# Two transformer blocks on one core: reordering the end of the first block's attention, one product for the convolution's mean, and key copies placed earlier

## The chip, the core and the metric

The kernel runs on one NeuronCore of one Trainium2 chip. Its engines run at the same time and meet only through semaphores: TensorE (PE) for matrix products and transposes, VectorE (DVE) and ScalarE (ACT) for elementwise work, GpSimd (POOL), and SyncE (SP), which issues nearly all DMAs. The metric is the device time of one execution in microseconds (us); less is better. The kernel before takes 1967.19 us, the median of 3 runs (1966.86 to 1967.93).

## The reference

512 tokens of width 1024 go through one block of a first kind and two layers of a second kind. Cut to what matters here:

```python
# first block: pooling branch and stick-breaking attention side by side
proj = h @ w_in                      # u_pool (512) and q, k, v of 8 heads of 64
y_pool = multiscale_pool(u_pool, w_pool_mix, pool_scale) @ w_br_pool
z = (q @ k.T) * scale                # per head, strictly causal
log_1mb = where(mask, log_sigmoid(-z), 0)
tail = reverse_cumsum(log_1mb) - log_1mb
attn = where(mask, exp(log_sigmoid(z) + tail), 0)
y_sb = (attn @ v) @ w_br_sb
gates = sigmoid(h @ w_gate + b_gate)
merged = gates_a * y_pool + gates_b * y_sb ; x = x + rmsnorm(merged @ w_out)
x = x + rmsnorm(square(relu(rmsnorm(x) @ w_up)) @ w_down)

# each of the two layers of the second block
y_attn = latent attention, 8 heads, softmax over 512 keys
u = a * sigmoid(gt) ; u = depthwise_conv(u, 31 taps) + bias
mu = mean(u over 512 channels) ; u = silu(layernorm(u))
x = x + concat(y_attn, u) @ w_o
x = x + (silu(zg) * zv) @ w_down     # after a 3-tap convolution
```

## The kernel before

Everything is kept transposed: 128 channels on the partitions, 512 tokens along the free axis, so a tile is 128x512. A product of fp32 accuracy is made of three products of rounded parts: each operand is split into a high part (ACT rounds it) and a low part (DVE subtracts). `mm3` issues the three matmuls, at lines 2124, 2125 and 2126. Weights come by DMA in chunks of 128x512 through a ring of four slots, each used in this order: SP loads `w_raw`, ACT makes `w_hi` (`split1`, line 809; `split2`, line 1112), DVE makes `w_lo` (`split_lo`, recorded at line 1394 as all `tensor_tensor` are), PE uses it. The load of chunk n waits for the low part of chunk n-4. The two sets of PSUM banks are `bank_a` and `bank_b`, four banks each.

The order on each engine is written out by hand; no scheduler moves anything. An engine executes its queue in that order, so an instruction that waits holds all that stand behind it.

**First block.** 64 chunks (numbers 0 to 63) of the input and gate projections, `fill(n)`, 12 matmuls each, are interleaved with 32 steps of attention (`STEPS`; a step is one head and one block of 128 keys). `STEP_CHUNKS` says how many chunks stand in each step. Step g of PE is: its chunks, `scores(g+1)`, `log_sums(g)` (line 2258, products with a triangular matrix that add the log terms to the scores), `values(g-1)`. Between `scores` and `log_sums` ACT computes a softplus in three activations (lines 935, 937, 939), DVE two more operations, ACT rounds (line 946), DVE makes the low part. Between `log_sums` and `values` ACT takes the exponential (line 942), DVE masks, ACT rounds (line 952), DVE makes the low part. `ended_in(g)` names the projections that a step completes; ACT moves them out of PSUM (`put_out`), the last gate projection among them.

After the last step stand, on PE: chunk 63, `values(31)`, the pooling mix (chunk 64, `N_MIX`, four `mm3` on `pool_hi` and `pool_lo`), 16 transposes of the raw input's first half into `bank_a` (line 2315; DVE copies them to `x_t[0:4]`, line 1629), and the output projection of the attention, chunks `N_SB0` to `N_SB0+3`, each four `mm3` into `bank_a`, one for each tile of `o_hi` and `o_lo`. Small transposes of parameter rows (lines 2326 to 2330) stand ahead of the third of them. ACT copies each head's result out of PSUM with `head_out` and rounds it at line 977.

**Second block.** Both layers run the same lines. In a layer's attention PE interleaves 32 steps of softmax attention with projections (`beside`) and the taps of the convolution (`conv_taps`, line 2499). The four groups of 128 channels of the convolution are taken out by ACT with `base(j)` (line 1195). `copy_key(q, hd)` (line 1181) copies the shared rotary part of the key into the key buffers of pair parity q, two activations for each head. Step g has `scores2(g)`, the maximum on DVE (line 1985), the exponential on ACT (line 1252), the normalisation on DVE (lines 1976 and 1978), four transposes (line 2583) and a copy on ACT (line 1261), and the products with the values (line 2602). `scores2(g)` waits for the exponential of step g-2. In step 28 stands `conv_mean`, line 2628: four fp32 products of a matrix of ones with the four convolution tiles, summed in one bank.

## Time and profile before

| | us |
|---|---|
| median of 3 runs | 1967.19 |
| the profiled execution | 1966.88 |
| its span, first to last instruction | 1965.2 |
| PE busy | 1918.6 |
| DVE busy | 1098.3 |
| ACT busy | 919.1 |
| mean granted clock of PE, as a share of full | 0.993 |

The views used are the list of what each engine waited for, the timelines of single engines (start, duration, line, operation, output and inputs; in brackets the idle time before it and what ended it), the busy time and granted clock in chosen stretches, and the chain of work that ended last. Consecutive matmuls overlap in the records: one of 128x512 in fp32r is shown with 0.39 us and starts 0.23 us after the one before it, so lengths are taken from start to start.

### The profile page before, as it was taken

To read this page: it belongs to the slowest core of one execution; us is meant where nothing else is said; L and a number is where in the kernel's file an instruction comes from. 1 tells how busy PE (TensorE), PEld (TensorE's weight loads), DVE (VectorE), ACT (ScalarE), POOL (GpSimd) and SP (SyncE) were. 2 spreads that over 40 slices of the span, in tenths; PEclk is the share of its full clock that TensorE was granted. 3 is DMA by queue.
4 is the path that set the end of the run, shared out by engine and by line. 5 is a ranking of instruction groups with operands and counts; after the bars stand their busy time and mean duration, and the time that the engine had idled before them with its cause. 6 is when DMAs were issued, how large, how long until landed. Compare 5 with 4: busy or idle time off the path is not lost.

```text
span 1965.2 us, 27214 instructions
## 1 busy us (share of the span) xinstructions
PE 1918.6 (98%) x9157; PEld 1527.4 (78%) x9157; DVE 1098.3 (56%) x1862; ACT 919.1 (47%) x1662; POOL 93.1 (5%) x128
## 2 busy tenths in 40 slices
PE   8999989899999989999999999999999999999998
PEld 6878778688888867756888888888846788888887
DVE  4555456643343347646666666536646657666634
ACT  5656664444433334556544434434455654434433
POOL 2110000000000000010020000000020020000000
PEclk9999999899999999999999999999999999999999
DMA  4122212222222222531233333223441132333222
GB/s 142 56 74 69 67 65 97 70 97 96 96 97 96 97 85 72 112 75 38 70 92 97 91 102 99 99 96 91 109 91 38 42 98 87 98 102 97 92 97 103
DMA packets 169795, 171.38 MB, mean 87 GB/s; under 512 B 48662, under 2 KB 123372, under 8 KB 169708
## 3 DMA queue, kind: packets, MB, share of 16 engines
q1 hardware_dynamic: 169604, 170.21, 29.2%
q8 instruction: 52, 0.85, 0.2%
q14 instruction: 35, 0.29, 0.0%
q10 hardware_dynamic: 104, 0.03, 0.0%
HBM read 159.24 MB, written 2.10 MB: 82 GB/s over the span
## 4 chain that ended last, share of the span: by engine, by line
PE 90%; DVE 5%; ACT 2%; issue 1%; POOL 1%; DMA 1%; SPq 0%; DVEq 0%; ACTq 0%; POOLq 0%
PE bank_b L2124 15%; PE bank_b L2125 15%; PE bank_b L2126 15%; PE bank_a L2124 13%; PE bank_a L2125 12%; PE bank_a L2126 12%; PE bank_b L2499 2%; PE bank_a L2258 2%; PE bank_b L2602 1%; PE bank_a L2583 1%; DVE w_lo L1394 1%; DVE arena L1397 1%; DVE arena L1394 1%; PE bank_a L2499 1%; DVE x_t L1394 0%
## 5 line engine op out<-in xcount | busy, mean ns | idle before, releaser
L1394 DVE TENSOR_TENSOR w_lo<-w_raw,w_hi 128x512 fp32r<-128x512 f32 (+3 forms) x621 | 420.0, 688 | 597.9 <-ACT w_hi L1112 372.8
L1112 ACT ACTIVATE w_hi<-w_raw 128x512 fp32r<-128x512 f32 (+3 forms) x396 | 233.5, 599 | 442.4 <-PE bank_b L2126 225.1
L2124 PE MATMUL bank_b<-h_hi,w_hi 128*128 128x512 f32 x944 | 370.4, 392 | 0.5 <-DVE w_lo L1394 0.4
L2125 PE MATMUL bank_b<-h_lo,w_hi 128*128 128x512 f32 x944 | 367.6, 389 | 0.0
L2126 PE MATMUL bank_b<-h_hi,w_lo 128*128 128x512 f32 x944 | 367.6, 389 | 0.0
L809 ACT ACTIVATE w_hi<-w_raw 128x512 fp32r<-128x512 f32 x225 | 138.0, 628 | 240.9 <-PE bank_b L2126 125.2
L2124 PE MATMUL bank_a<-h_hi,w_hi 128*128 128x512 f32 x592 | 234.1, 396 | 15.2 <-DVE h_lo L1397 14.3
L2125 PE MATMUL bank_a<-h_lo,w_hi 128*128 128x512 f32 x592 | 232.6, 393 | 0.0
L2126 PE MATMUL bank_a<-h_hi,w_lo 128*128 128x512 f32 x592 | 232.3, 392 | 0.0
L2124 PEld LDWEIGHTS bank_b<-h_hi,w_hi 128*128 128x128 f32 x944 | 177.2, 188 | 39.0 <-DVE w_lo L1394 1.5
L2125 PEld LDWEIGHTS bank_b<-h_lo,w_hi 128*128 128x128 f32 x944 | 177.2, 188 | 37.2 <-issue 1.2
L2126 PEld LDWEIGHTS bank_b<-h_hi,w_lo 128*128 128x128 f32 x944 | 177.2, 188 | 36.9
L2124 PEld LDWEIGHTS bank_a<-h_hi,w_hi 128*128 128x128 f32 x592 | 112.5, 190 | 42.4 <-issue 16.3
L2124 PE MATMUL bank_b<-split,w_hi 128*128 128x512 f32 x348 | 139.2, 400 | 0.9 <-issue 0.9
L2126 PE MATMUL bank_b<-split,w_lo 128*128 128x512 f32 x348 | 135.6, 390 | 0.0
L2125 PE MATMUL bank_b<-split,w_hi 128*128 128x512 f32 x344 | 134.0, 389 | 0.0
L2125 PEld LDWEIGHTS bank_a<-h_lo,w_hi 128*128 128x128 f32 x592 | 112.5, 190 | 23.9 <-issue 0.5
L2126 PEld LDWEIGHTS bank_a<-h_hi,w_lo 128*128 128x128 f32 x592 | 112.4, 190 | 23.6
L2124 PE MATMUL bank_a<-split,w_hi 128*128 128x512 f32 x312 | 121.8, 390 | 3.3 <-DVE split L1394 3.3
L2126 PE MATMUL bank_a<-split,w_lo 128*128 128x512 f32 x312 | 121.4, 389 | 0.0
L2125 PE MATMUL bank_a<-split,w_hi 128*128 128x512 f32 x312 | 121.4, 389 | 0.0
L1397 DVE SCALAR_TENSOR_TENSOR arena<-arena,cols_all 128x512 f32<-128x512 f32 x176 | 120.3, 745 | 0.0
(280 smaller groups left out, 2565.4 us busy)
## 6 DMA issues: line engine op xcount, KB each, us to landing
w_raw<-in_w_up_dram SPq DMA_DIRECT2D x240, 256.0 KB, 3.1
w_raw<-in_w_down_dram SPq DMA_DIRECT2D x152, 256.0 KB, 2.5
arena<-arena SPq DMA_DIRECT2D x32, 270.0 KB, 3.9
w_raw<-in_w_in_dram SPq DMA_DIRECT2D x64, 128.0 KB, 2.3
w_raw<-in_w_gate_dram SPq DMA_DIRECT2D x32, 256.0 KB, 2.7
w_raw<-in_w_in_dram SPq DMA_DIRECT2D x32, 256.0 KB, 2.6
w_raw<-in_w_o_dram SPq DMA_DIRECT2D x32, 256.0 KB, 2.6
w_raw<-in_w_out_dram SPq DMA_DIRECT2D x16, 256.0 KB, 2.7
```

What stands on the lines that cost most here:

```text
L809: nc.scalar.activation(w_hi[:, s, :], w_raw[:, s, :], ACT.Copy).then_inc(w_round, 1)
L1112: nc.scalar.activation(w_hi[:, s, 0:c], w_raw[:, s, 0:c], ACT.Copy).then_inc(w_round, 1)
L1394: return nc.vector.tensor_tensor(out_, a, b, op)
L1397: return nc.vector.scalar_tensor_tensor(out=out_, in0=a, scalar=s, in1=b, op0=op0, op1=op1)
L2124: nc.tensor.matmul(out_, a_hi, b_hi, start=start, stop=False, skip_group_check=loose)
L2125: nc.tensor.matmul(out_, a_hi, b_lo, start=False, stop=False, skip_group_check=loose)
L2126: return nc.tensor.matmul(out_, a_lo, b_hi, start=False, stop=stop, skip_group_check=loose)
L2258: last = nc.tensor.matmul(bank_a[:, g % 2, z0:z0 + n], tri[:, 0 if kb2 == kb else 1, :], part[:, hd, off:off + n], start=False, stop=kb2 = ...
L2499: last = nc.tensor.matmul(conv_banks[j][rows, :], diag[:, r, rows], stacks[j % 2][:, c, SHIFTS * r:SHIFTS * r + S], start=r == 0, stop=r = ...
L2583: last = nc.tensor.transpose(bank_a[:, g % 2, c], prob[:, g % TT, c], ident[:, :])
L2602: last = nc.tensor.matmul(bank_b[rows, i % 2, c], vv[:, kb, i, rows], pts[(2 * j + hd) % len(pts)][:, kb * P:kb * P + P], start=kb == 0, s ...
```

## The change

- **Fill chunk 63** moves from behind `values(30)` into step 31, ahead of `log_sums(31)`. `STEP_CHUNKS` gets a last 1 for its last 0, and with it the chunk's rounding and low part move into step 30 on ACT and DVE.
- **The pooling mix** moves ahead of `values(31)`. Its inputs are rounded on ACT at the start of step 31, and DVE makes two of the low parts at the start and two at the end of step 31. `pool_hi` and `pool_lo` change places in memory.
- **The 16 transposes** and the four copies to `x_t` move to the beginning, behind chunk 3.
- **The output projection** begins as soon as seven heads are out and leaves its fourth bank to the last; the rounding of `o_f` is done tile by tile. The parameter transposes move one chunk later.
- **The mean** of the convolution: DVE adds the four tiles in steps 3, 11 and 19 into `ssum`, and PE does one product.
- **The copies of the second key buffer** move ahead of `base(0)` on ACT, in both layers.

```diff
-STEP_CHUNKS = (2, 2, 2, 1) * (STEPS // 4 - 1) + (2, 2, 2, 0)
+STEP_CHUNKS = (2, 2, 2, 1) * (STEPS // 4)
+SUM_STEPS = (3, 11, 19)
-        pool_hi, pool_lo = split[:, 0:4, :], sq_r
+        pool_hi, pool_lo = sq_r, split[:, 0:4, :]
# ACT, first block
+                if g == STEPS - 1:
+                    act.wait_ge(pool_ready, HT)
+                    for t in range(HT):
+                        nc.scalar.activation(pool_hi[:, t, :], pooled[:, t, :], ACT.Copy).then_inc(pool_round, 1)
+                if g == STEPS:
+                    put_out("gate", 7, 2)
...
-            for g in range(HT):
-                act.wait_ge(pool_ready, g + 1)
-                nc.scalar.activation(pool_hi[:, g, :], pooled[:, g, :], ACT.Copy).then_inc(pool_round, 1)
-            act.wait_ge(w_used, N_MIX)
-            put_out("gate", 7, 2)
+            def round_o(t):
+                act.wait_ge(o_out, 2 * t + 2)
+                nc.scalar.activation(o_hi[:, t, :], o_f[:, t, :], ACT.Copy).then_inc(o_round, 1)
+            for t in range(HT - 1):
+                round_o(t)
             split1(N_SB0 + 1)
+            head_out(STEPS - 1)
+            round_o(HT - 1)
             split1(N_SB0 + 2)
-            head_out(STEPS - 1)
-            act.wait_ge(o_out, 2 * PAIRS)
-            for t in range(HT):
-                nc.scalar.activation(o_hi[:, t, :], o_f[:, t, :], ACT.Copy).then_inc(o_round, 1)
# ACT, second block
                     if g == 0:
+                        copy_key(1, 0)
+                        copy_key(1, 1)
                         base(0)
                         stage_k(1)
                         base(1)
-                        copy_key(1, 0)
-                    if g == 1:
-                        copy_key(1, 1)
# DVE, first block
-            for n in range(SLOTS, AHEAD):
+            for n in range(SLOTS, SLOTS + 2):
                 split_lo(n)
+            dve.wait_ge(xt_late, 1)
+            for f in range(4):
+                nc.vector.tensor_copy(x_t[:, f, :], bank_a[:, f, :]).then_inc(xt_out_late, 1)
+            for n in range(SLOTS + 2, AHEAD):
+                split_lo(n)
...
+                if g == STEPS - 1:
+                    dve.wait_ge(z_ready, STEPS)
+                    rest_pool(0)
+                    rest_pool(1)
...
                 elif g == STEPS - 1:
-                    split_lo(N_MIX - 1)
                     split_lo(N_MIX)
+                    rest_pool(2)
+                    rest_pool(3)
...
             split_lo(N_SB0)
+            for t in range(HT - 1):
+                rest_o(t)
+            split_lo(N_SB0 + 1)
# DVE, second block
+                def add_conv(j):
+                    dve.wait_ge(conv_ready, was[conv_ready.name] + j + 1)
+                    if j > 1:
+                        dve.wait_ge(conv_sum, was[conv_sum.name] + j - 1)
+                    tt(ssum[:, :], conv[:, 0, :] if j == 1 else ssum[:, :], conv[:, j, :], ALU.add).then_inc(conv_sum, 1)
...
+                    if g in SUM_STEPS:
+                        add_conv(SUM_STEPS.index(g) + 1)
# PE
+                if n == SLOTS - 1:
+                    for t in range(TT):
+                        for f in range(4):
+                            last = nc.tensor.transpose(bank_a[:, f, t * P:t * P + P], x_in[t][:, 0, f * P:f * P + P], ident[:, :])
+                    last.then_inc(xt_late, 1)
+            pe.wait_ge(xt_out_late, 4)
             scores(0)
...
-            fill(N_MIX - 1)
-            values(STEPS - 1)
...
             last.then_inc(w_used, 1)
+            values(STEPS - 1)
             pe.wait_ge(attn_exp, STEPS)
-            pe.wait_ge(o_out, 2 * PAIRS)
-            for t in range(TT):
-                for f in range(4):
-                    last = nc.tensor.transpose(bank_a[:, f, t * P:t * P + P], x_in[t][:, 0, f * P:f * P + P], ident[:, :])
-            last.then_inc(xt_late, 1)
+            pe.wait_ge(o_out, 2 * PAIRS - 1)
             for k in range(HT):
-                if k == 2:
+                if k == 3:
...
-                wide(bank_a, s, o_hi[:, k, :], o_lo[:, k, :], k == 0, k == HT - 1)
+                wide(bank_a, s, o_hi[:, k, :], o_lo[:, k, :], k == 0, k == HT - 1,
+                     late=(3, o_out, 2 * PAIRS) if k == 0 else None)
...
-                    for j in range(HT):
-                        pe.wait_ge(conv_ready, was[conv_ready.name] + j + 1)
-                        last = nc.tensor.matmul(bank_b[:, 3, :], ones[:, :], conv[:, j, :], start=j == 0, stop=j == HT - 1)
-                    last.then_inc(mean_ready, 1)
+                    pe.wait_ge(conv_sum, was[conv_sum.name] + HT - 1)
+                    nc.tensor.matmul(bank_b[:, 3, :], ones[:, :], ssum[:, :], start=True, stop=True).then_inc(mean_ready, 1)
```

PE at the end of the first block's attention, the first row of each piece, before: `log_sums(31)`, `values(30)`, chunk 63 (`h_hi`), `values(31)`, the mix (into `bank_b`), the 16 transposes, the output projection.

```order
L2258 MATMUL bank_a<-split,tri 128x512 [waits l_ready]
...
L2124 MATMUL bank_a<-split 128x384 [waits attn_ready]
...
L2124 MATMUL bank_b<-h_hi,w_hi 128x512 [waits w_split]
...
L2124 MATMUL bank_a<-split 128x512 [waits attn_ready]
...
L2124 MATMUL bank_b<-split,w_hi 128x512 [waits gate_out,pool_split,w_split]
...
L2315 MATMUL bank_a<-ident,x_first 128x128 [waits o_out,attn_exp]
L2315 MATMUL bank_a<-ident,x_first 128x128 x15
L2124 MATMUL bank_a<-split,w_hi 128x512 [waits o_split,xt_out_late,w_split]
```

And now, from the chunk on:

```order
L2153 MATMUL bank_b<-h_hi,w_hi 128x512 [waits w_split]
...
L2287 MATMUL bank_a<-split,tri 128x512 [waits l_ready]
...
L2153 MATMUL bank_a<-split 128x384 [waits attn_ready]
...
L2153 MATMUL bank_b<-sq_r,w_hi 128x512 [waits gate_out,pool_split,w_split]
...
L2153 MATMUL bank_a<-split 128x512 [waits attn_ready]
L2154 MATMUL bank_a<-split 128x512
L2155 MATMUL bank_a<-split 128x512
L2153 MATMUL bank_a<-split,w_hi 128x512 [waits w_split,o_split,o_out,attn_exp]
```

The chunk now stands ahead of `log_sums(31)`, the mix ahead of `values(31)`, and the transposes are gone from here.

ACT at the same place, from the last `put_out` of step 30 to the rounding of the last head, before:

```order
L892 ACTIVATE arena<-bank_b,cols1 128x512 x2
L935 ACTIVATE arena<-bank_a 128x512 [waits z_ready,w_used]
...
L809 ACTIVATE w_hi<-w_raw 128x512 [waits w_used,w_land3]
L809 ACTIVATE w_hi<-w_raw 128x512 [waits w_used,w_land0]
L942 ACTIVATE arena<-bank_a 128x512 [waits c_ready,w_used]
L952 ACTIVATE split<-arena 128x512 [waits av_done,attn_masked]
L809 ACTIVATE w_hi<-w_raw 128x512 [waits w_used,w_land1]
L968 ACTIVATE split<-arena 128x512 [waits pool_ready] x4
...
L920 ACTIVATE arena<-bank_a 64x512 [waits av_done]
L977 ACTIVATE split<-arena 128x512 [waits o_out]
```

And now:

```order
L894 ACTIVATE arena<-bank_b,cols1 128x512 x2
L811 ACTIVATE w_hi<-w_raw 128x512 [waits w_used,w_land3]
L930 ACTIVATE sq_r<-arena 128x512 [waits pool_ready]
...
L941 ACTIVATE arena<-bank_a 128x512 [waits z_ready,w_used]
...
L894 ACTIVATE arena<-bank_b,cols1 128x512 [waits w_used]
...
L950 ACTIVATE arena<-bank_a 128x512 [waits c_ready]
L960 ACTIVATE split<-arena 128x512 [waits av_done,attn_masked]
L811 ACTIVATE w_hi<-w_raw 128x512 [waits w_used,w_land1]
L976 ACTIVATE split<-arena 128x512 [waits o_out] x3
L811 ACTIVATE w_hi<-w_raw 128x512 [waits w_used,w_land2]
L922 ACTIVATE arena<-bank_a 64x512 [waits av_done]
L976 ACTIVATE split<-arena 128x512 [waits o_out]
```

One weight rounding and the four of `pool_hi` now stand ahead of the softplus, the gate's way out ahead of the last exponential, and three of the four roundings of `o_hi` ahead of the last head's way out.

ACT where a layer's softmax attention begins, before: `base(0)`, `stage_k(1)`, `base(1)`, the copies of the second key buffer, one weight rounding, the first two exponentials.

```order
L1195 ACTIVATE arena<-bank_a,cols_all 128x512 [waits diag_used]
...
L1195 ACTIVATE arena<-bank_b,cols_all 128x512 [waits diag_used]
L1181 ACTIVATE h_hi<-split 64x512
L1181 ACTIVATE h_lo<-split 64x512
...
L1112 ACTIVATE w_hi<-w_raw 128x256 [waits w_used,w_land3]
L1252 ACTIVATE arena,soft<-bank_a,soft 128x512 [waits mx_step] x2
```

And now:

```order
L1187 ACTIVATE h_hi<-split 64x512
L1187 ACTIVATE h_lo<-split 64x512
...
L1201 ACTIVATE arena<-bank_a,cols_all 128x512 [waits diag_used]
...
L1201 ACTIVATE arena<-bank_b,cols_all 128x512 [waits diag_used]
L1118 ACTIVATE w_hi<-w_raw 128x256 [waits w_used,w_land3]
L1258 ACTIVATE arena,soft<-bank_a,soft 128x512 [waits mx_step] x2
```

The four copies have moved from behind `base(1)` to ahead of `base(0)`.

## Rows read from the trace of the kernel before

**Rows 1.** The page: busy time, share and instructions of each engine.

```profile
PE 1918.6 (98%) x9157; PEld 1527.4 (78%) x9157; DVE 1098.3 (56%) x1862; ACT 919.1 (47%) x1662; POOL 93.1 (5%) x128
```

**Rows 2.** Waits of PE: who was waited for, us in total, times, longest.

```profile
PE bank_a L2124 <- DVE h_lo L1397: 14.3, 2, 7.6
...
PE bank_a L2124 <- ACT arena L1252: 5.1, 6, 1.3
```

**Rows 3.** Timeline of PE, end of attention: start, us, line, tiles, [idle before].

```profile
262.98 2.82 PE L2258 MATMUL bank_a<-split,tri 128*128 128x512 f32 x8 [2.86 <-DVE split L1394]
...
266.56 0.39 PE L2124 MATMUL bank_b<-h_hi,w_hi 128*128 128x512 f32 x1
...
269.31 0.39 PE L2124 MATMUL bank_a<-split 128*128 128x512 f32 x1
...
273.05 1.94 PE L2315 MATMUL bank_a<-ident,x_first 128*128 128x128 f32 x16
278.25 0.47 PE L2124 MATMUL bank_a<-split,w_hi 128*128 128x512 f32 x1 [3.27 <-DVE split L1394]
```

**Rows 4.** Stretches: us, busy PE, PEld, DVE, ACT, POOL, granted clock, DMA share, GB/s.

```profile
262.98:266.73 3.75, 3.75 (x12) 3.56 (x13) 1.82 (x4) 1.27 (x3) 0.00 (x0) 0.54 0.39 130
...
275.00:278.25 3.25, 0.00 (x0) 0.03 (x1) 3.23 (x6) 3.21 (x7) 0.00 (x0) 1.00 0.08 30
```

**Rows 5.** Chain that ended last: an earlier `log_sums` of the same shape.

```profile
207.53 1.53 PE bank_a L2258 x8
```

**Rows 6.** Timeline of ACT, end of attention.

```profile
258.57 0.60 ACT L935 ACTIVATE arena<-bank_a 128x512 f32<-128x512 f32 x1 [2.82 <-PE bank_a L2126]
...
267.39 0.61 ACT L809 ACTIVATE w_hi<-w_raw 128x512 fp32r<-128x512 f32 x1
267.91 2.18 ACT L968 ACTIVATE split<-arena 128x512 fp32r<-128x512 f32 x4
```

**Rows 7.** Timeline of DVE, end of attention.

```profile
260.52 0.69 DVE L1397 SCALAR_TENSOR_TENSOR arena<-bank_a,arena 128x512 f32<-128x512 f32 x1 [5.28 <-ACT arena L939]
...
262.23 1.16 DVE L1394 TENSOR_TENSOR split<-arena,split 128x512 fp32r<-128x512 f32 x2 [0.49 <-ACT split L946]
...
275.02 2.48 DVE L1629 COPY x_t<-bank_a 128x512 f32<-128x512 f32 x4 [1.93 <-PE bank_a L2315]
277.42 2.49 DVE L1394 TENSOR_TENSOR split<-arena,split 128x512 fp32r<-128x512 f32 x4
```

**Rows 8.** Timelines of DVE and PE at the beginning: `k_lo` of pair 0, `scores(0)`.

```profile
31.52 0.68 DVE L1394 TENSOR_TENSOR arena_r<-bank_b,arena_r 128x512 fp32r<-128x512 f32 x1
...
34.92 0.32 PE L2124 MATMUL bank_a<-arena_r 64*128 64x128 f32 x1
```

**Rows 9.** Timeline of PE: `conv_mean`; the chain: one such product.

```profile
926.47 3.60 PE L2628 MATMUL bank_b<-arena,ones 128*128 128x512 f32 x8
...
952.84 0.86 PE bank_b L2145 x2
```

**Rows 10.** Timeline of ACT behind `conv_mean`.

```profile
931.24 0.60 ACT L1261 ACTIVATE arena<-bank_a 128x512 f32<-128x512 f32 x1 [3.30 <-PE bank_a L2583]
```

**Rows 11.** Timeline of DVE, the maximum behind the addition of step 11.

```profile
885.62 0.69 DVE L1985 TENSOR_REDUCE soft<-bank_a 128x1 f32<-128x512 f32 x1 [2.46 <-PE bank_a L2126]
```

**Rows 12.** Timelines of PE, ACT, DVE and SP where the first layer's attention begins.

```profile
852.13 0.50 PE L2124 MATMUL bank_a<-h_hi 128*128 128x512 f32 x1 [1.32 <-ACT arena L1252]
...
847.93 0.69 ACT L1195 ACTIVATE arena<-bank_b,cols_all 128x512 f32<-128x512 f32 x1 [5.37 <-PE bank_b L2499]
848.65 0.63 ACT L1181 ACTIVATE h_hi<-split 64x512 fp32r<-64x512 f32 x1
...
851.32 0.67 ACT L1252 ACTIVATE arena<-bank_a,soft 128x512 f32<-128x512 f32 x1
...
848.79 1.38 DVE L1985 TENSOR_REDUCE soft<-bank_a 128x1 f32<-128x512 f32 x2 [5.40 <-PE bank_a L2126]
...
843.70 1.39 SPq L608 DMA_DIRECT2D w_raw<-in_w_ukv_dram  x2
```

More of the change, by code:

```diff
@@ L165 @@
     "diag_used": (0, HT * GROUPS), "conv_ready": (0, HT),
-    "mean_ready": (0, 1), "dev_ready": (0, HT), "ln_out": (0, HT), "silu_ready": (0, HT), "cu_round": (0, HT),
+    "conv_sum": (0, HT - 1), "mean_ready": (0, 1), "dev_ready": (0, HT), "ln_out": (0, HT), "silu_ready": (0, HT), "cu_round": (0, HT),
     "cu_ready": (0, HT), "zp_zero": (0, 2), "z_out": (0, 2 * F2T), "z_mid": (0, 2 * F2T), "z_tap": (0, 2 * F2T),
@@ L503, in two_blocks @@
         conv_ready = sem("conv_ready")
+        conv_sum = sem("conv_sum")
         mean_ready = sem("mean_ready")
@@ L1565, in rest_v, with rest_pool @@
                 rest(v_lo[i % 2], bank_b[:, b + 1, :], v_hi[i % 2]).then_inc(stage_ready, 1)
-            for n in range(SLOTS, AHEAD):
+            for n in range(SLOTS, SLOTS + 2):
                 split_lo(n)
+            dve.wait_ge(xt_late, 1)
[3 more added lines that the diff above has]
+                split_lo(n)
+            def rest_pool(t):
+                dve.wait_ge(pool_round, t + 1)
+                rest(pool_lo[:, t, :], pooled[:, t, :], pool_hi[:, t, :]).then_inc(pool_split, 1)
             rest_out("qk", 0, 0)
@@ L1616, in _, with rest_o @@
             split_lo(N_SB0)
+            def rest_o(t):
+                dve.wait_ge(o_round, t + 1)
+                rest(o_lo[:, t, :], o_f[:, t, :], o_hi[:, t, :]).then_inc(o_split, 1)
+            for t in range(HT - 1):
+                rest_o(t)
+            split_lo(N_SB0 + 1)
             dve.wait_ge(rows2_land, 16 * (8 + (1 + GROUPS) * DEPTH2))
@@ L1620, in _ @@
                                       rows_tap[n].rearrange("r (s c) -> r s c", s=SHIFTS)).then_inc(tap_turned, 1)
-            dve.wait_ge(pool_ready, HT)
-            for g in range(HT):
-                dve.wait_ge(pool_round, g + 1)
-                rest(pool_lo[:, g, :], pooled[:, g, :], pool_hi[:, g, :]).then_inc(pool_split, 1)
-            split_lo(N_SB0 + 1)
-            split_lo(N_SB0 + 2)
-            dve.wait_ge(xt_late, 1)
-            for f in range(4):
-                nc.vector.tensor_copy(x_t[:, f, :], bank_a[:, f, :]).then_inc(xt_out_late, 1)
-            for t in range(HT):
-                dve.wait_ge(o_round, t + 1)
-                rest(o_lo[:, t, :], o_f[:, t, :], o_hi[:, t, :]).then_inc(o_split, 1)
+            rest_o(HT - 1)
+            split_lo(N_SB0 + 2)
             split_lo(N_SB0 + HT - 1)
@@ L2310, in _ @@
             last.then_inc(w_used, 1)
+            values(STEPS - 1)
             pe.wait_ge(attn_exp, STEPS)
-            pe.wait_ge(o_out, 2 * PAIRS)
-            for t in range(TT):
-                for f in range(4):
-                    last = nc.tensor.transpose(bank_a[:, f, t * P:t * P + P], x_in[t][:, 0, f * P:f * P + P], ident[:, :])
-            last.then_inc(xt_late, 1)
+            pe.wait_ge(o_out, 2 * PAIRS - 1)
             for k in range(HT):
-                if k == 2:
+                if k == 3:
                     pe.wait_ge(y_ready, HT)
@@ L2333, in _ @@
                 s = use(N_SB0 + k)
-                if k == 0:
-                    pe.wait_ge(xt_out_late, 4)
                 pe.wait_ge(o_split, k + 1)
-                wide(bank_a, s, o_hi[:, k, :], o_lo[:, k, :], k == 0, k == HT - 1)
+                wide(bank_a, s, o_hi[:, k, :], o_lo[:, k, :], k == 0, k == HT - 1,
+                     late=(3, o_out, 2 * PAIRS) if k == 0 else None)
             pe.wait_ge(cols_out, 1 + 3 * DEPTH2)
```

1 line of the change is left out of this document (removed).

## Prediction, made before the changed kernel ran

> **What bounds the kernel now.** I read the page's first part, then what TensorE (PE) waited for, then the timelines of the engines around those waits. PE is busy for 98% of the span [rows 1], so the kernel ends when PE has worked off its queue: time goes down only where PE has less work, waits less, or runs at a higher clock. The list of waits [rows 2] shows two that this change does not touch, 14.3 us in total for two normalisations, and 5.1 us in six waits for an exponential on ACT. Two more, 2.86 and 3.27 us, stand in the timeline of PE at the end of the first block's attention [rows 3]. Behind the first of them the granted clock is low: in the stretch from 262.98 to 266.73 it is 0.54, which is almost all at the lower of the two levels, 1.2 GHz; behind the second it is full [rows 4]. PE had been idle just before the fall. DVE is half idle over the span and ACT more than half [rows 1], so work moved to them costs nothing unless it stands in a chain that PE waits for. That has to be looked at place by place.
>
> **End of the first block's attention.** I go through it in the old trace's clock.
>
> *Chunk 63 ahead of log_sums(31).* Before, PE has nothing from the end of values(29) until the low part of the log terms is there: 2.86 us [rows 3]. A chunk is 266.56 to 269.31, 2.75 us [rows 3]. It fits into the gap with 0.1 us left, if the gap's end does not move. The end is set by ACT, DVE, ACT, DVE: softplus from 258.57 [rows 6], DVE at 260.52, low part at 262.23 [rows 7]. The change puts a weight rounding (0.61, and 0.52 from its start to the next) and four pool roundings (2.18) [rows 6] ahead of the softplus on ACT, 2.70 us; ACT is idle there for 2.82 us [rows 6]. It fits, by 0.1 us. On DVE one low part and two of the pool's come in, each about 0.62 (2.49 for four, [rows 7]), into 5.28 us of idle time [rows 7]; the two of the pool start only with scores(31), at 258.6, and end at 259.9, ahead of 260.52. So the gap's end stays at 262.98, give or take 0.3. Of the 2.86 us about 0.15 are left: **-2.7 us**.
>
> *The low clock behind it.* log_sums(31) takes 2.82 us [rows 3], and 1.53 us for the same eight matmuls elsewhere [rows 5], a loss of 1.29; over the whole stretch of 3.75 us at 0.54 the loss is at most 0.46 of it, 1.7 [rows 4]. I take **-1.6 us**, nearer the upper end because the three matmuls of values(30) are in it too. The bounds: 0, if the clock falls all the same, and -1.7.
>
> *The mix ahead of values(31).* Before, chunk 63 covered the chain exponential, mask, rounding, low part. Now the mix does, also 12 matmuls. With log_sums(31) at full clock it ends at 264.5, values(30) at 265.1, and the mix runs to 267.9. For that ACT takes the gate out (two, from 263.1 to 264.3), then the exponential, to 265.3; mask 265.6; rounding 266.2; low part on DVE 266.9. values(31) waits for nothing, with 1 us to spare. The mix itself wants the third and fourth low part of the pool: DVE is done with the second pair of its 1.16 [rows 7] at 263.4, chunk 64's low part at 264.0, the two at 264.6 and 265.2; PE needs them at 266.5 and 267.2. The price is 0.
>
> *The output projection.* Before, behind the transposes, PE waits 3.27 us [rows 3]: DVE copies x_t (2.48) and only then makes o_lo [rows 7]. Now both the copies and the late head are out of the way. Three tiles of o_hi stand on ACT behind the rounding of chunk 65, 266.7 to 268.3; their low parts on DVE go from 267.5 to 269.3, the first at 268.1. values(31) ends at 268.55, so the projection starts there, with 0.4 to spare. The last head leaves PSUM at 269.3, and the fourth bank wants it at 270.6. Chunk 66 is split at 269.9 and wanted at 271.3, the fourth tile and chunk 67 at 271.5 and wanted at 274.0 or later. SP is not in the way: the load of chunk 67 goes out earlier than before, since it waits for the low part of chunk 63. ACT and DVE then lag behind PE more than before by some 5 us, but both have idle time while four chunks of the projection run, and the next thing that PE wants of them is 12 us off. **-3.27 us**; the bound on the other side is one or two of these margins missed, +1.5.
>
> *The transposes* cost PE 1.94 us [rows 3] wherever they stand: removed here, added behind chunk 3, sum 0, with 0.2 us of changing between kinds of work on either side. There DVE stops for them in front of the low parts of chunks 6 and 7 and of q and k. The transposes run from 29.6 to 31.5, the copies (2.48) to 34.0, two weight parts to 35.2, q and k to 36.4, against 32.2 before [rows 8]. scores(0), which wants them, moves from 34.92 [rows 8] to 37.0. The wait, if my margins are off, is under 1 us. The loads queued on SP behind those low parts go out 4 to 5 us later; their first user, chunk 10, is at about 50 us.
>
> Sum of this place: -7.6 us.
>
> **The mean by one product.** Before, eight passes take 3.60 us, in the chain 3.44; one product of the same size is two passes of 0.86 us in all [rows 9]. A quarter of 3.44 stays: -2.58 us in each layer. Is PE what counts there? Behind the product ACT sits idle 3.30 us until PE gives it a transpose [rows 10], more than the 2.58, so it takes all of it with 0.7 left, and the chain behind keeps its distances. What DVE gets are three additions of 0.69 a layer. Each stands behind a maximum, ahead of the normalisation of an exponential taken before; the idle time up to the next maximum is 2.46 us at the shortest of the three places [rows 11], and the transposes that want that normalisation come some 4 us later. Hidden; without the cover it would be 6 times 0.6, 3.7 us. **-5.16 us** for both layers.
>
> **The key copies.** At the start of a layer's attention PE waits 1.32 us for the first exponential. ACT does base(1) at 847.93, the four copies from 848.65 (0.63 the first), a weight, and the exponential at 851.32; DVE has had the maximum ready from 849.45, half of its 1.38 behind 848.79 [rows 12]. Without the copies ACT ends base(1) at 848.6 and the weight at 849.0, waits for the maximum and ends the exponential at 850.3. PE could use it from 850.8 (852.13 less 1.32). All of the wait goes, with half a microsecond to spare. Two things could take its place: the four copies now stand ahead of base(0), in 5.37 us of idle time [rows 12] less 2.3; and the weight must have landed. SP issues it at 843.70 to 845.1 [rows 12]; the trace has it used at 850.99 and earlier nothing, so by that row alone the gain lies between 0 and 1.32. I take 1.32: the issue ends 3.5 us before ACT would want the weight, and I expect it landed by then. **-2.64 us** for both layers.
>
> **Sum:** -7.6 -5.16 -2.64 = -15.4 us. Against the profiled execution, 1966.88, that is 1951.5; that execution lies 0.3 below the median of 1967.19, so 1951.8 for the median.
>
> **A rule weighed.** The clock fell behind the wait of 2.86 us and not behind that of 3.27 us [rows 3, 4]. So the length of a wait alone does not decide it. The Trainium skill (TensorE: Matmul & The Clock Gate, "Part 1: The HAM clock gate") says that what watches PE's activity is free-running and does not start with the kernel; the trace agrees as far as these two rows go. By that rule the fall belongs to this execution rather than to the kernel, and 1.6 us of my sum may be missing in the median: that is the first rival.
>
> **The rivals.**
> 1. *The clock gives nothing back.* The runs behind the median may not have had the low stretch, or a new one comes at another place, such as behind the two long normalisations, whose waits stay. For it: the two rows above. Against it: the three runs lie within 1.1 us, less than one such loss. Time 1951.8 + 1.6 = 1953.4.
> 2. *The chains on ACT and DVE become the bound* at the end of the first attention. Margins there are 0.1 to 1 us. If ACT starts the softplus late and the first or the fourth o_lo comes late, 1 to 3.3 us return: 1953 to 1955. For it: the margins. Against it: the sum in the old trace's own starts and durations.
> 3. *The second block gives back a part*: the weight lands late (2.6 us for both layers) or the additions hit the softmax (up to 3.7): 1954.4 to 1955.5.
> 4. *Slower than before.* DVE stands still in front of xt_late, and the loads behind the low parts of chunks 6 and 7 go out 5 us later. If the ring did not recover from that, each chunk up to the end of the fill would wait a little. It decides when PE waits at chunk 10 and on; for a loss over 15.4 us some 55 chunks would have to wait 0.3 us each or more, giving 1968 or above. Against it: chunk 10 is wanted some 12 us after its load goes out.
> 5. *It does not do what it says*: PE is not the bound in the tail of the attention and the mean's 5.16 us come back as waits for ACT: 1957.
>
> **How the numbers follow.** Forecast 0.68; rival 1 0.10; rival 2 0.10; rival 3 0.07; rival 4 0.01; rival 5 0.04. The likeliest gives 1951.8. The low end is 1949.8: my margins and switches 0.4, and 1.6 if a low stretch elsewhere gets shorter. The high end is 1955.5, which takes in rivals 1 to 3. A measurement here tells apart some 0.2%, 3.9 us; faster than 1963.3 are all cases but rival 4 and mishaps that add up: faster 0.97, same 0.02, slower 0.01.
>
> **What would show it.** In the profile after: no wait above 0.4 us for log_sums(31), and clock 1.00 around it; no wait ahead of the output projection, which starts some 8 us earlier in the kernel's time; transposes near 29.6 and no wait at scores(0) near 37; x2 in place of x8 in the mean, with the waits for the exponential in the attention at 1.25 us a layer in place of 2.6. A new entry in the list of PE's waits, above 0.5 us, would name the step that is wrong. Most at risk are the two margins of 0.1 us ahead of log_sums(31) and the landing of the weight.

## The result

| | before | after |
|---|---|---|
| median, same chip | 1967.03 us (4 runs, 1965.69 to 1967.93) | 1947.30 us (4 runs, 1946.86 to 1947.55) |
| ratio | | 0.9903, 95% interval 0.9890 to 0.9915 |
| profiled execution | 1966.88 | 1947.42 |
| its span | 1965.2 | 1945.7 |
| mean granted clock | 0.993 | 0.996 |

The changed kernel is 19.7 us faster, where 15.4 was forecast; 1947.3 lies below the range, whose low end was 1949.8. Two later sets on other occasions gave 1947.51 and 1948.38 (ratios 0.9908 and 0.9910). Over all 13 runs its median is 1947.65 (1946.86 to 1950.29), against 1966.48 for 68 runs of the kernel before (1963.09 to 1968.97): 18.7 us; by the means, 1966.4 and 1948.0, it is 18.4.

**The profile after.** Busy time of each engine, from the page:

```profile
PE 1909.3 (98%) x9145; PEld 1523.1 (78%) x9145; DVE 1101.0 (57%) x1868; ACT 918.9 (47%) x1662; POOL 93.0 (5%) x128
```

What PE waited for (us in total, times, longest):

```profile
PE bank_a L2153 <- DVE h_lo L1402: 14.3, 2, 7.5
...
PE bank_a L2153 <- ACT arena L1258: 2.5, 4, 0.7
```

Lines moved by 29 on PE: L2124 is now L2153. Against [rows 1] PE has 12 matmul records less, six in each mean, and is busy 9.3 us less. Against [rows 2] the two normalisations are unchanged, and the waits for the exponential are 2.5 us in four where there were 5.1 in six: both of 1.3 are gone. The two waits of [rows 3] have left the list, and no new entry has come. Timeline of PE at the end of the first attention (start, us, line, tiles), to be read beside [rows 3]:

```profile
263.54 0.39 PE L2155 MATMUL bank_b<-h_hi,w_lo 128*128 128x512 f32 x1
264.04 1.60 PE L2287 MATMUL bank_a<-split,tri 128*128 128x512 f32 x8
...
269.56 0.39 PE L2153 MATMUL bank_a<-split,w_hi 128*128 128x512 f32 x1
```

`log_sums(31)` takes 1.60 us in place of 2.82. It begins 0.50 us after the last matmul of chunk 63 began, where 0.23 is usual: 0.27 us of the wait is left, 0.11 of it as idle time (264.04 less 263.54 and 0.39), which is too little for the view to show. The output projection begins at 269.56, in place of 278.25, with no wait. The granted clock there, with PE's busy time (stretch, us, busy, clock, DMA share, GB/s):

```profile
261.00:264.00 3.00, 2.93 (x13) 1.00 0.00 0
264.00:267.00 3.00, 2.96 (x15) 1.00 0.21 78
```

DVE's part of the chain, against [rows 7]:

```profile
263.29 1.16 DVE L1399 TENSOR_TENSOR split<-arena,split 128x512 fp32r<-128x512 f32 x2 [0.50 <-ACT split L954]
```

`log_sums(31)` starts 0.75 us after this row, as it did before (262.23 and 262.98). So it is still the low part of the log terms that sets its start; the chunk just fills the time.

The beginning (against [rows 8]), the mean (against [rows 9]) and the first layer's attention (against [rows 12]):

```profile
28.68 1.91 PE L2319 MATMUL bank_a<-ident,x_first 128*128 128x128 f32 x16
...
35.97 0.32 PE L2153 MATMUL bank_a<-arena_r 64*128 64x128 f32 x1
...
914.98 1.02 PE L2656 MATMUL bank_b<-ssum,ones 128*128 128x512 f32 x2
```

```profile
838.67 0.41 ACT L1118 ACTIVATE w_hi<-w_raw 128x256 fp32r<-128x256 f32 x1
839.67 0.69 ACT L1258 ACTIVATE arena<-bank_a,soft 128x512 f32<-128x512 f32 x1 [0.59 <-DVE soft L2012]
```

The weight is rounded at 838.67, straight behind `base(1)`, so it had landed; ACT then waits for the maximum, not for the load.

**Where the 19.5 us between the two profiled executions went.** I set the starts of the same matmuls in the two timelines against each other; a step in the difference is time gained or lost at that place.

| place | forecast | step |
|---|---|---|
| end of the first attention, with what the transposes cost at the beginning | -7.6 | -8.1 |
| key copies, layers 1 and 2 | -2.64 | -1.6, -1.6 |
| mean, layers 1 and 2 | -5.16 | -2.6, -2.6 |
| start of the kernel, ahead of all that is changed | 0 | -0.7 |
| low clock behind the two long normalisations | 0 | -1.1 |
| query projection of the second layer, at 1432.59 before | 0 | -1.1 |

The first three rows are 16.5 us. The last three are 2.9 us that no part of the change touches. At the start it is a wait for DVE, shown with 0.68 us at 14.44 before and not in the profile after; in the two later profiles of the changed kernel the same place comes 0.6 and 0.9 us later than in this one.

The first row can be taken apart, from start to start of the matmuls in both timelines:

| piece | before | after | step | forecast |
|---|---|---|---|---|
| wait and chunk 63 | 259.78 to 262.98, 266.56 to 269.31 | 260.83 to 264.04 | -2.74 | -2.7 |
| `log_sums(31)`, `values(30)` | 262.98 to 266.56 | 264.04 to 266.07 | -1.55 | -1.6 |
| mix, `values(31)` | 269.31 to 273.05 | 266.07 to 269.56 | -0.25 | 0 |
| transposes and the wait behind them | 273.05 to 278.25 | 1.77 us, at the beginning | -3.43 | -3.27 |
| output projection and on | 278.25 to 350.11 | 269.56 to 341.30 | -0.12 | 0 |

The last row of the table ahead of this one is a wait for a weight. Of the two profiles of the kernel before, only the first has it, at 1432.59:

```profile
1432.59 0.47 PE L2124 MATMUL bank_b<-split,w_hi 128*128 128x512 f32 x1 [0.89 <-issue]
```

SP was loading the weight chunks of the query projection, and one of its issues took 1.51 us; first before, then the same place in `e4_same`, two issues:

```profile
1427.12 1.51 SPq L608 DMA_DIRECT2D w_raw<-in_w_uq_dram  x1
...
1426.53 0.95 SPq L608 DMA_DIRECT2D w_raw<-in_w_uq_dram  x2
```

It is a slow DMA issue. The wait is absent in the repeated kernel before (`e4_same`) and in `e7_adds`, it stands with 0.57 us in `e5_chunk`, and it came back, without any reason in the program, in `e10_busy16` at 1421.52. So it belongs to executions, not to either kernel.

### The profile page after: what moved, and what is told of

Same layout as the page of the kernel before. It is cut to its first block, busy times and chain, and to the rows that moved or that the text cites. A ratio compares the mean times of both kernels' runs of the same rounds, so it can differ in the third digit from the quotient of the medians.

```text
span 1945.7 us, 27200 instructions
## 1 busy us (share of the span) xinstructions
PE 1909.3 (98%) x9145; PEld 1523.1 (78%) x9145; DVE 1101.0 (57%) x1868; ACT 918.9 (47%) x1662; POOL 93.0 (5%) x128
## 4 chain that ended last, share of the span: by engine, by line
PE 91%; DVE 5%; ACT 1%; issue 1%; POOL 1%; DMA 0%; SPq 0%; DVEq 0%; ACTq 0%; POOLq 0%
PE bank_b L2153 15%; PE bank_b L2155 15%; PE bank_b L2154 15%; PE bank_a L2153 13%; PE bank_a L2155 12%; PE bank_a L2154 12%; PE bank_b L2528 2%; PE bank_a L2287 1%; PE bank_b L2631 1%; PE bank_a L2612 1%; DVE w_lo L1399 1%; DVE arena L1402 1%; PE bank_a L2528 1%; DVE arena L1399 1%; DVE x_t L1399 0%
## 5 line engine op out<-in xcount | busy, mean ns | idle before, releaser
L2153 PE MATMUL bank_b<-h_hi,w_hi 128*128 128x512 f32 x944 | 370.5, 392 | 0.4 <-DVE w_lo L1399 0.4
L2153 PE MATMUL bank_a<-h_hi,w_hi 128*128 128x512 f32 x592 | 233.8, 395 | 15.2 <-DVE h_lo L1402 14.3
L2153 PEld LDWEIGHTS bank_b<-h_hi,w_hi 128*128 128x128 f32 x944 | 177.2, 188 | 38.9 <-issue 1.6
L2153 PEld LDWEIGHTS bank_a<-h_hi,w_hi 128*128 128x128 f32 x592 | 112.2, 189 | 42.1 <-issue 16.3
L2153 PE MATMUL bank_b<-split,w_hi 128*128 128x512 f32 x344 | 137.6, 400 | 0.0
L2153 PE MATMUL bank_a<-split,w_hi 128*128 128x512 f32 x312 | 121.7, 390 | 0.0
```

The lines of the kernel that those rows point to most:

```text
L2153: nc.tensor.matmul(out_, a_hi, b_hi, start=start, stop=False, skip_group_check=loose)
```

## The experiments

Each is a kernel of its own. Those named "the kernel before with" start from before, and have the rest of the change left out.

### The three parts alone, and the kernel before again

`e1_end` has all edits of the first block, `e2_mean` the additions and the single product, `e3_key` the copies:

```diff
-                        base(0)
-                        stage_k(1)
-                        base(1)
                         copy_key(1, 0)
-                    if g == 1:
                         copy_key(1, 1)
+                        base(0)
+                        stage_k(1)
+                        base(1)
```

> Only the end of the first block's attention is changed (chunk 63, mix, transposes, output projection); the mean and the key copies are as before. Theory 'sum of parts': the two traces differ by 8.1 us over this place (transposes +1.76 at the beginning, -9.84 at the end), so 1967.0 - 8.1 = 1958.9 in the median, ratio 0.9959. The prediction's term was -7.6: 1959.4. Rival 'the rest belongs to this part': the 2.8 us that no part owns (0.7 at the start, 1.1 of clock behind the normalisations, 1.1 of one late DMA issue in layer 2) come with the shift in time of this part: -10.9, 1956.1.

> Only the convolution's mean is changed: three additions on DVE, one product on PE. Sum of parts: -5.2 (2.61 and 2.58 in the two layers), 1961.8. Rival: the one late DMA issue in layer 2, 1.1 us, disappears because the program or its timing is another: -6.3, 1960.7. If DVE's additions cost anything, less than 5.2 is gained.

> Only the copies of the second key buffer stand earlier. The prediction's term was the shown idle time, -1.32 a layer, 1964.4. Theory 'a wait costs more than its idle time': counted from start to start the trace after is 1.61 and 1.71 us shorter at this place, so -3.3 and 1963.7. Rival as above: with the late DMA issue gone as well, -4.4, 1962.6.

> The kernel before, unchanged, as a kernel of its own. It shows what one kernel's executions and profiles scatter: the theory 'chance of the profiled execution' expects another length of the stretches at 1.2 GHz behind the two normalisations (10.3 us each in the trace of before), another start (0.7 us) and in some profiles no late DMA issue in layer 2 (1.1 us), with a ratio of 1.000 within 0.0007. The rival 'belongs to the kernel' expects the late issue again at the same place.

| kernel | median us (runs) | ratio to before, 95% interval | step at its place in its trace |
|---|---|---|---|
| e1_end | 1955.56 (5) | 0.9945, 0.9931 to 0.9958 | -8.1 |
| e2_mean | 1960.55 (6) | 0.9968, 0.9956 to 0.9980 | -2.6, -2.6 |
| e3_key | 1962.67 (11) | 0.9983, 0.9974 to 0.9992 | -1.6, -1.6 |
| e4_same | 1966.08 (11) | 0.9996, 0.9987 to 1.0005 | |

Before was 1966.51 beside them. Each part gives its gain alone, so the three mechanisms do not lean on each other, as far as these runs tell: in the medians they are worth 10.9, 6.0 and 3.8 us, together 20.7, where the whole change gave 17.8 to 19.7 in its three sets, and the intervals are wider than the difference. In the traces they are worth 8.1, 5.2 and 3.2; the difference, 4.2 us in all, is not work or waits that the change touches. The intervals of the medians are some 2.5 us to either side for the first two, so a single one does not contradict its trace. The wait at 1432.59 is absent in all four traces.

### The end of the attention, cut in two

`e5_chunk` has chunk 63 and the mix moved; `e6_trans` only the transposes and the copies of `x_t`:

```diff
+                if n == SLOTS - 1:
+                    for t in range(TT):
+                        for f in range(4):
+                            last = nc.tensor.transpose(...)
+                    last.then_inc(xt_late, 1)
+            pe.wait_ge(xt_out_late, 4)
             scores(0)
...
-            for t in range(TT):
-                for f in range(4):
-                    last = nc.tensor.transpose(...)
-            last.then_inc(xt_late, 1)
```

> The kernel before with only chunk 63 ahead of log_sums(31), the pooling mix ahead of values(31), and the pool's and the last gate's steps on ACT and DVE that go with them; transposes and output projection stand as before, so the wait of 3.27 us stays. The whole reordering of this place gave 10.9 us in the median and 8.1 in the aligned traces. Theory A (a low-clock stretch follows one of the two waits in most executions, and moves to the other if one is gone): this part gives its wait of 2.86 and 0.2 more, and only part of the low clock, 3.0 to 4.0 us, 1962.5 to 1963.5, with a low stretch behind the wait that stays in the profile. Rival (the low clock belongs to the first wait alone): 5 to 6 us, 1960.5 to 1961.5, with full clock around 270 to 285.

> The kernel before with only the 16 transposes and the copies of x_t moved behind chunk 3; chunk 63, the mix and the order of the output projection as before, so the wait of 2.86 us stays. Theory A: this part gives its wait of 3.27 and some 0.3 more, and on average about 0.6 of low clock: 3.5 to 4.2 us, 1962.3 to 1963.0; with e5_chunk it adds up to less than 10.9. Rival (the parts add): e5_chunk and this give 10.9 together, this one 5. If the low parts of o have another thing in their way than the copies, a wait over 0.5 us stays ahead of the output projection and the gain is under 3 us.

1963.19 (ratio 0.9983, 0.9974 to 0.9992) and 1962.80 (0.9984, 0.9975 to 0.9993), with before at 1966.49: 3.3 and 3.7 us. Together 7.0, below the 10.9 of the whole reordering and below the lower end of its interval, 8.3. The traces tell why. `e5_chunk`, PE:

```profile
269.54 1.94 PE L2329 MATMUL bank_a<-ident,x_first 128*128 128x128 f32 x16 [0.77 <-ACT arena L920]
274.75 0.76 PE L2139 MATMUL bank_a<-split,w_hi 128*128 128x512 f32 x1 [3.27 <-DVE split L1397]
275.31 0.63 PE L2140 MATMUL bank_a<-split,w_hi 128*128 128x512 f32 x1
```

and its clock (columns as above):

```profile
273.00:276.00 3.00, 1.25 (x3) 0.62 0.00 0
276.00:279.00 3.00, 3.00 (x8) 0.50 0.24 83
```

The wait of 2.86 is gone, but a new one of 0.77 for the last head has come, and here low clock stands behind the wait of 3.27: the matmuls take 0.63 us, 0.43 from start to start, and it costs 2.7 us there. Of 3.5 us that this execution was ahead at 274.75, 0.8 were left at 281.20. `e6_trans`, PE:

```profile
276.08 0.47 PE L2126 MATMUL bank_a<-split,w_hi 128*128 128x512 f32 x1 [1.40 <-DVE split L1394]
```

The transposes had covered part of the chain to the low parts of `o`. Without them, and with `o` still rounded behind the last head, 1.40 of the wait stay; the low clock behind the first wait stays too. The second expectation named this case ("another thing in their way than the copies") with a gain under 3 us, and it came with 3.7 in the median, 2.2 at the place in the trace. Without the low clock the places give 2.0 us in `e5_chunk`, 2.2 in `e6_trans` and 6.5 in `e1_end`: the missing 2.3 us are nearly the two rests of a wait, 0.77 and 1.40. So the two halves complete each other: the reordered output projection is what makes the wait disappear after the transposes are gone. Both profiles have low clock behind one of the waits that stay. That it goes reliably only when both waits are gone is what the next table supports; two profiles alone could not.

### Where the clock falls

This table takes the profiled executions at hand. "Both waits" are those of 2.86 and 3.27 us (1.40 in `e6_trans`).

| profiles | low clock behind the first wait | behind the second |
|---|---|---|
| before, e4_same, e7_adds | yes, 1.6 us lost | no |
| e2_mean | yes, 1.6 us | yes, 2.8 us |
| e11_key2 | yes, 1.6 us | yes, 1.6 us |
| e3_key | no | no |
| e5_chunk, first wait gone | | yes, 2.7 us |
| e6_trans, second wait 1.40 | yes | no |
| e1_end, the changed kernel three times, e9, e10: neither wait | none here | none here |

With both waits the loss was 0 to 4.4 us, some 2.1 on average over the six profiles. The same program has it or not: `e3_key` is identical to before up to the second block, and its clock there is 1.00 (columns as above):

```profile
264.00:267.00 3.00, 3.00 (x17) 1.00 0.56 175
```

### The additions on DVE

The kernel before with the additions, and PE's four products kept:

```diff
+                    if g in SUM_STEPS:
+                        add_conv(SUM_STEPS.index(g) + 1)
```

> The kernel before with DVE's three additions in each layer added, while PE keeps its four products for the mean; nothing reads the sum. The prediction has the additions hidden: same as before, 1966.5 within 0.7, and the start-to-start times of PE between 852 and 926 unchanged. Rival: they hit the softmax, up to 0.6 us each, 1968 to 1970, so that the mean's whole gain would have been larger without them.

1966.50 (ratio 1.0001, 0.9992 to 1.0010), and no step in the differences of PE's starts within either layer's attention. The additions are hidden.

### The changed kernel again

> The changed kernel once more, for more executions beside those of its parts. If the parts add, it is the time before less 10.9, 6.3 and 3.3, 1946.0; the first four runs had 1947.3. The kernel before scatters over 4.7 us in 22 runs. If that scatter comes from the low stretches behind the two waits at the end of the first attention, the changed kernel, which has neither, scatters over less than 2.5 us in 11 runs; if it comes from elsewhere, over 3.5 us or more.

> The changed kernel unchanged, beside e9_busy48 and e10_busy16: 1947.4, within 0.7, with low clock behind both waits for a normalisation.

1947.51 (4 runs, 1947.01 to 1950.29; ratio 0.9908, 0.9892 to 0.9923) and 1948.38 (5 runs, 1947.83 to 1949.14; ratio 0.9910, 0.9897 to 0.9924). The second is 0.3 above what was expected. Expected was a scatter under 2.5 us in 11 runs if it came from the two removed waits, over 3.5 if from elsewhere. It was 3.3 in the 4 runs of that set and 3.4 over all 13, so part of it is elsewhere. Against the kernel before, 5.9 us in 68 runs, the widths can't be compared, since more runs spread wider; the standard deviations are 1.0 and 1.3 us, too close to tell apart with 13 runs. What else moves can be seen in their traces: the start differs by 0.6 to 0.9 us, and the loss behind the two normalisations by up to 0.9 us.

### Keeping PE busy in the normalisation waits

The changed kernel with transposes of a constant into a free bank, 48 or 16 in each of the two long waits:

```diff
+            def keep_on(mixed):
+                pe.wait_ge(mix_out, mixed)
+                for _ in range(48):
+                    nc.tensor.transpose(bank_a[:, 3, 0:P], ident[:, :], ident[:, :])
...
             total_squares(0, 0, 0, False)
+            keep_on(4)
```

> The changed kernel, with 48 transposes of a constant into a bank that is free, put on PE into each of the two long waits for a normalisation (6.7 and 7.6 us of idle time, behind which the profiles show 4 to 6 us of work at the lower clock, a loss of 2.0 to 3.2 and 1.9 to 2.8 us). 16 transposes take 1.9 us, so 48 fill 5.8 us and end a microsecond or more ahead of the wait's end. Theory (what the low clock costs depends on PE standing idle, and is a part of the scatter of these times): full clock behind both waits, the work there takes its full-clock time, 4 to 5 us less, 1942.5 to 1943.5, and little scatter, below 2 us. Rival (small transposes don't hold the clock): same as the changed kernel, 1947.4. Second rival: they delay the chain on DVE or the products behind, 1948 to 1950.

> As e9_busy48 with 16 transposes at the beginning of each of the two waits, 1.9 us, after which 4.7 and 5.6 us stay idle. Theory: a wait of 3 us is followed by low clock in most executions but not in all, so one of 4.7 and 5.6 us is followed by it as before: 1946.5 to 1947.5. Rival: a shorter idle time takes the low stretch away here, 1943.

`e9_busy48`: 1946.37 (4 runs, 1946.17 to 1947.49), 2.0 below the changed kernel beside it, and 1.3 below the median of its 13 runs. PE behind the first wait:

```profile
361.95 5.40 PE L2180 MATMUL bank_a<-ident 128*128 128x128 f32 x48
368.82 0.47 PE L2153 MATMUL bank_a<-h_hi,w_hi 128*128 128x512 f32 x1 [1.47 <-DVE h_lo L1402]
369.12 0.39 PE L2154 MATMUL bank_a<-h_lo,w_hi 128*128 128x512 f32 x1
```

and further on:

```profile
391.60 1.12 PE L2174 MATMUL bank_b<-ssum,ones 128*128 128x512 f32 x2 [0.74 <-DVE ssum L1399]
```

With 1.47 us of idle time in place of 6.70 the clock stays full, and 1.93 us are gained by 371. Of these 1.0 come back as a wait for DVE's sum 20 us later. Behind the second wait, 2.14 us of idle time, the matmuls were at full clock for the first three and then low for about eight, so that only some 0.5 us was saved. The mechanism is shown at the first wait, by one profile. The expected 4 to 5 us were wrong in two ways: the second wait kept a fall, and a stretch at low clock is worth less than its length where another engine is next to bound. Its interval (ratio to before 0.9884 to 0.9914) and that of the changed kernel beside it (0.9897 to 0.9924) overlap, so that this version beats both is likely, not shown.

`e10_busy16`: 1948.78 (5 runs, 1948.15 to 1951.36), expected 1946.5 to 1947.5. The low stretches stayed, as the theory had it, behind idle times of 4.96 and 5.64 us. The time is 0.4 above the changed kernel beside it; its profile holds two slow DMA issues that cost about 1 us each.

### Doubling the wait for the first exponential

```diff
+                    if q == 1 and hd == 0:
+                        for h in range(2):
+                            nc.scalar.activation(ssum[64 * h:64 * h + 64, :], kr_hi[ND:P, :].bitcast(F32), ACT.Copy)
```

> The kernel before with two more activations of the copies' size (64x512, 0.63 us each) on ACT ahead of the second key buffer's copies, into a buffer that is free, so that the first exponential of each layer comes 1.26 us later and PE's wait of 1.32 us doubles. Theory (a wait costs its shown idle time and some 0.3 more once, since idle time is counted from the end of overlapping matmuls): PE's idle time grows by 1.26 in each layer and the kernel by the same, 2.5 us, 1969.0, with full clock behind the wait. Rival (the cost is 1.2 times the idle time): 3.1 us, 1969.6. Second rival (a wait of 2.6 us is followed by low clock, as those of 2.86 and 3.27 are): 1.6 us more in each layer, 1972.

1969.65 (11 runs, 1967.04 to 1973.53; ratio 1.0021, 1.0012 to 1.0030), 3.2 us above before (1966.49 in the set ahead of it, 1966.18 beside it). PE, first layer:

```profile
852.47 0.50 PE L2127 MATMUL bank_a<-h_hi 128*128 128x512 f32 x1 [2.48 <-ACT arena L1255]
```

The wait grew from 1.32 [rows 12] to 2.48, and the starts behind it moved by 1.16 us in each layer: for each microsecond of added idle time the kernel took one more. That speaks for the theory and against a factor of 1.2. In the trace it makes 2.3 us, the median rose by 3.2 to 3.5. The two slowest of the 11 runs, 1972.28 and 1973.53, have a mean clock of 0.990, lower than any other run here; that fits the second rival, low clock behind the doubled waits in some executions, but no profile caught it.

## Why the prediction was right, and where it was off

The mechanisms were right and the sum was too small, so that the measured 1947.3 lies 2.5 us below the range. The steps that failed are sizes. The key copies were put at -2.64 and measured -3.2, the end of the attention at -7.6 and measured -8.1. The low clock was put at -1.6, the one pattern of one profile, and the sum had nothing for what else differs between executions (2.9 us in the profiled pair). The paragraphs below go through the terms; what remains open is said under "The rest".

**PE is the bound, and what it waits for sets the time: right.** Every wait and pass that left PE's queue left the time as well, in all three parts.

**Chunk 63 ahead of `log_sums(31)`: right.** The gap's end did not move: from the start of scores(31) to `log_sums(31)` it is 5.47 us before (257.51 to 262.98) and 5.48 after (258.56 to 264.04). ACT began the softplus at 259.62 with 0.22 us of idle time ahead of it, DVE had its two low parts of the pool done by 260.85, ahead of 261.58. About 0.15 us was to be left of the wait; 0.11 is left as idle time. The chunk fits with next to nothing to spare, and the place is still bound by the chain on ACT and DVE: a longer softplus or low part would show as a wait at once.

**The low clock, -1.6: right in this pair of executions, too small as an average.** `log_sums(31)` went from 2.82 to 1.60 us. Rival 1 (the clock gives nothing back) did not happen: of the profiles without both waits none has low clock at this place. But the forecast took the one pattern of one profile. The profiles show that an execution may have a second low stretch behind the wait of 3.27 us, worth 1.6 to 2.8, or none at all. The average is 2.1.

**A rule weighed.** The Trainium skill (TensorE: Matmul & The Clock Gate, "Part 1: The HAM clock gate") calls what watches the activity free-running. The runs agree, as far as they can: the same program up to the second block has the fall behind one wait in before, behind both in `e2_mean` and behind none in `e3_key`. What I drew from it, that 1.6 us may be missing in the median, had the wrong sign: with two waits that can each be followed by a fall, taking both away gives more on average (2.1 us) than the one fall that was seen.

**The output projection, -3.27: right as a whole,** 3.4 from start to start. It starts with no wait. `e6_trans` shows that the copies of `x_t` alone were not what stood in the way: 1.40 us stay without the new order of the rounding. The prediction named both, and did not price them apart.

**The transposes, 0: right.** They cost 1.77 us at the beginning, from start to start. They start at 28.68 (forecast 29.6), `scores(0)` at 35.97 (37.0), with no wait; 0.7 of either difference is the earlier start of this execution. Leaving the old place also took away 0.2 us of changing from the mix to the transposes (272.62 to 273.05, where 0.23 is usual), which is most of the 0.25 of the mix.

**The mean, -5.16: right.** 2.6 and 2.6 in the traces, and `e7_adds` shows the additions hidden.

**The key copies, -2.64: mechanism right, size too small.** The steps are 1.6 us in each layer, in the changed kernel and in `e3_key` alike, where 1.32 was taken. This is the term that was mis-sized by its reading. The idle time in brackets counts from the end of a matmul, and that end overlaps the next start: before, the matmul ahead of the wait starts at 850.42 and shows 0.39 us, but one that is followed at once leaves PE free after 0.23. From start to start the gap is 852.13 - 850.42 = 1.71, less 0.23 is 1.48. The first matmul behind it starts the next after 0.34 instead of 0.23, another 0.11. So a wait shown with 1.32 us costs 1.6. The wait of 3.27 us went the same way, with 3.4; of the other 0.35 us that the end of the attention gave above its sum, 0.25 is in the mix. The two places make 1.1 of the 4.1 us that lie between the forecast gain, 15.4, and that of the profiled pair, 19.5.

**The rest.** In the profiled executions the remaining 2.9 us are chance: start, normalisations and a slow issue. In the medians they should average out, and do not quite: 16.5 from the traces, with 0.5 more for the average of the low stretches, are 17.0, against 18.7 over all runs (18.4 by the means). The mean clock says where to look. It is 0.9932 over the runs of before and 0.9952 over those of the changed kernel, and within before a run with 0.001 less is 1.4 us longer. The difference of 0.002 is then worth 2.8 us, where the sum has 1.6 for the clock: 14.9 us without the clock and 2.8 of it are 17.7. The three profiled executions of before (with `e7_adds`) fit this: they average 1965.4, 1.0 us less than all runs, and their clock averages 0.9937. So the low stretches seem to be more frequent over all runs than in the profiles, and the clock's term too small by some 1.2 us. That is a correlation and not an experiment; the last 0.7 to 1 us stays open.

**The range** failed on its low side: below the sum it had 0.4 us for margins and 1.6 for the clock, 2.0 in all, where 1.1 were missing in the terms, some 1.2 more in the clock by the estimate above, and nothing stood for the scatter of the one execution from which every term was read. Rivals 2 to 5 did not happen: no new wait stands at the end of the attention, the weight was in time, DVE's stop at the beginning made no chunk late, and PE is the bound in the tail of the attention.

## What to carry to other kernels

Price a wait of PE from start to start, not by the idle time shown: gap between the starts, less the usual distance of two matmuls, plus the slower first step; here 1.6 for a wait shown as 1.32. The same count finds a wait that is too short to be shown, as the 0.27 us left ahead of `log_sums(31)`. Where low clock stands behind one of several waits of about 3 us, count it for the group of waits, as an average over executions, and rely on having it back only when all of them are gone. When two edits at one place each leave a rest of a wait (1.40 and 0.77 us here), measure them together before dropping either.

## What was not expected of the hardware

- A wait of 2.86 us was followed by the lower clock, 1.2 GHz, in 6 of 7 profiles, and one of 3.27 us, 15 us later, in 3 of 7. Waits of 1.32, 1.40 and 2.48 us had none behind them in any profile, and one of 2.14 us behind 48 small transposes had it, from the fourth matmul on. Behind the waits for the two normalisations, 4.96 to 7.57 us of idle time, it was there in all 13 profiles that have them.
- In the one profile taken, 48 transposes of 128x128 (5.4 us) kept the clock full across the first normalisation's wait of 6.7 us, but only in part behind the second; 16 of them at the beginning of either did not.
- In the burst of loads for the query projection the first two DMA issues on SyncE take 1.2 to 1.5 us in every profile and the others mostly 0.43 to 0.48, but now and then another takes 1.2 to 2.0, with nothing in the program that differs. Early in the burst, or just ahead of it, this made PE wait 0.6 to 0.9 us for the weight (once in the profiles of before and of `e5_chunk`, twice in that of `e10_busy16`); in `e4_same` and the profile after, such an issue stands later (1.56 us at 1435.88, 1.34 at 1423.01) and PE does not wait for it.
